# A wait for the last weight block ahead of the first row gather, in an eight-core encoder block with a PEER feed-forward

### What is the reference?

```python
h = x + merged @ w_out                       # merged: neighbourhood, pool and memory branches, gated
hn = rms_norm(h, ffn_norm_g)
q = (hn @ peer_w_q)                          # 8 heads x 2 x 128
s = einsum('bthpd,hpnd->bthpn', q, sub_keys) # scores against 2 x 128 keys a head
s1, i1 = top_k(s[..., 0, :], 16); s2, i2 = top_k(s[..., 1, :], 16)
top_s, pos = top_k(s1[:, None] + s2[None, :], 16)
eidx = (i1 * 128 + i2) at pos                # 16 experts a head and token, of 16384
g = softmax(top_s)
u_sel, v_sel = u[eidx], v[eidx]              # two rows of 1024 f32 each
a = gelu(einsum('btd,bthkd->bthk', hn, u_sel))
h = h + einsum('bthk,bthkd->btd', g * a, v_sel)
```

### What does the change do?

GpSimd gets one more wait, ahead of the loop over the picks. It is for the semaphore of the last weight block (expert3, load 21, ring buffer 3) at its full count, 16 for each load that this buffer has had: one from each DMA engine. Nothing else differs; the waits inside the loop stay, and `early_pick` is inside the loop.

```diff
     half = TOPK // 2
+    last = LOADS - 1
+    pool.wait_ge(sem["w_loaded"][last % RING], 16 * (last // RING + 1))
     for j in range(PICKS):
         if j == PICKS - APART:
             step(pool.tensor_copy(mem["latef"], mem["expert"][:, PICKS - APART:PICKS]))
```

### Where does the old version spend its time?

One profiled execution on the slowest core, in us unless ns is written; L12 is line 12 of the kernel. 1 busy time (PEld: TensorE's weight loads), 2 busy tenths in 40 slices (PEclk: granted clock), 3 DMA queues, 4 the chain that ended last, 5 costly groups with the idle time before them and its releaser, 6 DMA issues.

```text
span 359.6 us, 3318 instructions; the slowest of 8 cores (356.7 to 359.6 us)
## 1 busy us (share of the span) xinstructions
PE 251.9 (70%) x1168; PEld 100.2 (28%) x1168; DVE 175.4 (49%) x474; ACT 58.5 (16%) x157; POOL 116.5 (32%) x147
## 2 busy tenths in 40 slices
PE   6999789999994958686466652556660836666665
PEld 2555444644841535453000010100100200100011
DVE  1252224232302112999444459944469844645355
ACT  3144101334030001213000030000210100300001
POOL 2049924200000000753443441264431443457200
PEclk9999999999999899878855565585555785555558
DMA  7999999999999999999999999999999999999992
GB/s 179 333 330 331 326 333 341 331 318 344 341 341 348 330 336 340 337 343 333 335 348 345 344 332 329 321 346 343 329 334 346 335 346 341 335 331 343 324 319 108
DMA packets 15049, 117.30 MB, mean 326 GB/s; under 512 B 1845, under 2 KB 2614, under 8 KB 4026
## 3 DMA queue, kind: packets, MB, share of 16 engines
q0 software_dynamic: 9552, 67.11, 54.9%
q1 hardware_dynamic: 5336, 49.95, 41.8%
q10 hardware_dynamic: 146, 0.04, 0.0%
HBM read 116.84 MB, written 0.26 MB: 326 GB/s over the span
## 4 chain that ended last, share of the span: by engine, by line
DMA 63%; PE 23%; DVE 7%; issue 4%; POOL 3%; SPq 0%; ACT 0%; DVEq 0%
DMA ring<-in_uv,expert 40%; DMA ring<-in_w 23%; PE bank L519 5%; PE bank L247 4%; PE bank L177 4%; POOL ring L828 3%; PE bank L166 2%; PE bank L377 2%; PE bank L183 2%; PE bank L468 1%; PE bank L389 1%; DVE ring L1104 1%; DVE eq L1039 1%; DVE eq L1043 1%; PE bank L156 1%
## 5 line engine op out<-in xcount | busy, mean ns | idle before, releaser
L519 PE MATMUL bank<-ring,select 128*64 128x512 f32 x248 | 106.5, 977 | 81.1 <-DVE select L1112 81.1
L828 POOL DMA_INDIRECT ring<-in_uv,expert x62 | 71.7, 1157 | 169.1 <-PE bank L519 92.9
L1104 DVE CUSTOM_DVE_ANT_0 ring<-ring,hn 128x1024 f32<-128x1024 f32 x64 | 78.2, 1225 | 70.7 <-DMA ring<-in_uv,expert 70.5
L519 PEld LDWEIGHTS bank<-ring,select 128*64 128x64 f32 x248 | 18.8, 193 | 168.2 <-DVE select L1112 163.1
L708 ACT ACTIVATE gelu<-dot 128x1 f32<-128x1 f32 x64 | 13.0, 203 | 166.4 <-DVE dot L1104 166.3
L247 PE MATMUL bank<-ring,xs 128*64 128x512 f32 x96 | 21.9, 597 | 2.6 <-DMA ring<-in_w 2.6
L468 PE MATMUL bank<-ring,hgT 128*64 128x256 f32 x128 | 17.9, 438 | 4.8 <-DMA ring<-in_w 4.8
L1112 DVE TENSOR_SCALAR select<-both_halves,gelu,share 128x64 f32<-128x64 f32 x62 | 20.0, 322 | 0.4 <-ACT gelu L708 0.3
L177 PE MATMUL bank<-ring,xg 128*128 128x512 f32 x32 | 16.8, 668 | 0.2 <-DMA ring<-in_w 0.2
L257 PE MATMUL bank<-ring,memnT 128*128 128x512 f32 x32 | 14.2, 595 | 1.0 <-DVE memnT L856 1.0
L468 PEld LDWEIGHTS bank<-ring,hgT 128*64 128x64 f32 x128 | 10.9, 158 | 10.9 <-issue 4.1
(11 more groups left out here) (225 smaller groups left out, 264.3 us busy)
## 6 DMA issues: line engine op xcount, KB each, us to landing
ring<-in_w SPq DMA_DIRECT2D x20, 2048.0 KB, 33.0
ring<-in_w SPq DMA_DIRECT2D x2, 1024.0 KB, 13.6
ring<-in_w SPq DMA_DIRECT2D x3, 512.0 KB, 9.3
mem<-in_mem SPq DMA_DIRECT2D x1, 1024.0 KB, 17.8
keysT<-in_keysT SPq DMA_DIRECT2D x1, 1024.0 KB, 33.5
ring<-in_uv,expert POOLq DMA_INDIRECT x62, 30.1
xT<-in_xT SPq DMA_DIRECT2D x4, 192.0 KB, 7.3
ring<-in_w SPq DMA_DIRECT2D x2, 256.0 KB, 3.9
```

The source lines that it names most:

```text
L519: last = pe.matmul(bank[7][half * T:(half + 1) * T, :], mem["select"][:, j % NSEL, :], v_row(j)[:, half], start=(j == 0), stop=False, skip ...
L828: pool.indirect_dma_start(out=gather_buffer(mem, j), out_offset=None, in_=io["uv"], in_offset=bass.IndirectOffsetOnAxis(ap=mem["expert"][: ...
L1104: dve.tensor_tensor_reduce(out=u, in0=u, in1=mem["hn"], scale=1.0, scalar=0.0, op0=ALU.mult, op1=ALU.add, accum_out=mem["dot"][:, j:j + 1] ...
```

### What were the times without the change?

| | |
|---|---|
| median of 3 runs | 361.28 us |
| profiled execution, its own time | 361.74 us |
| its span, slowest core (core 6) | 359.6 us |
| spans of the 8 cores | 356.7 to 359.6 us |
| mean granted TensorE clock of the cores | 0.756 to 0.771 |
| busy: PE, DVE, POOL, ACT | 70%, 49%, 32%, 16% |
| DMA: moved, mean rate over the span | 117.30 MB, 326 GB/s |
| of it gathers (q0); weights and inputs (q1) | 67.11 MB, 54.9% of 16 engines' span; 49.95 MB, 41.8% |
| chain that ended last: DMA; PE; DVE; POOL | 63%; 23%; 7%; 3% |

### What was expected?

The prediction took the DMA engines to bound the kernel from 122 us on. Idle terms of 1.3, 1.5, 0.8 and 0.4 us summed to 4.0 on 361.3, giving 365.3 us; it then predicted 365.2, range 363.3 to 367.8.

### What happened to the run time?

Run time went up by 2.0%.

The changed kernel takes 368.78 us (median of 4 runs, 368.18 to 369.88) against 361.27 us before: 7.5 us more, a ratio of 1.020 with a 95% interval of 1.0164 to 1.0235. The whole interval lies above 1, so the change makes the kernel slower; whether by less or by more than 2% it leaves open. The forecast was 4.0 us. (The ratios are estimated from the single runs and so differ a little from the quotients of the medians.)

What follows compares the result with a forecast made beforehand.

Steps and rivals of the forecast that it cites:

- the direction: Whole kernel: the change makes it slower; chances 0.53 slower by over 1%, 0.43 within 1%, 0.04 faster by over 1%.
- The DMA engines bound the kernel, and the order of the transfers costs nothing.: From 122 us to the end: DMA engines fully busy at about 340 GB/s; reordering weights and gathers adds no time.
- The last block lands near 156.7 us.: Weights after expert1: without gathers sharing the engines, some 4.2 MB land in about 12.4 us after 144.3, near 156.7.
- GpSimd's issue 1.3 us, completion and start 1.5 us.: Between last weight block and first gather's rows: idle of 1.3 us for the issue, 1.5 us for completion and start.
- The engines do not finish together, which adds perhaps 0.4 us.: At the last weight block: waiting for all engines, which finish unevenly, adds perhaps 0.4 us.
- The second gather follows late, 0.8 us.: After the first gather: the second is issued 3.9 us later, the first fills 3.1, leaving 0.8 us idle.
- VectorE's later selection and dot products add nothing.: VectorE: second selection moves from 154.5 to about 160, first dot product from 165.4 to about 171, with nothing added.
- a way to end not slower: Queues after the gap: delayed gathers give back 1.9 us lost waiting for buffers (190 us at 0.99), so 363.4 us.

### Why was the prediction wrong: the direction held, the size of the drain did not?

The main cause of the slowdown: the wait empties all 16 DMA engines in a kernel that they bound, and nearly every transfer that they do not make in that time comes at the end. Over the eight cores the rate between 148 and 180 us fell from 338 to 245 GB/s, which is 8.8 us of transfers; 7.5 us of it appear in the time. Of the 8.8 us, 2.7 are lost while the engines run dry one by one, 3.5 while all are empty and 2.6 in the restart. With the same wait placed behind six issued gathers the kernel took 360.76 us against 360.49, so the wait itself is free. With an added drain 100 us later instead of the new wait it took 367.11 us against 360.55, so the loss does not need this place.

Step by step:

- "The DMA engines bound the kernel, and the order of the transfers costs nothing." Held. With 3 us of small GpSimd operations put between the wait and the first gather the kernel took 3.4 us more (4.2 when each kernel is compared with its own kernel before), so the empty time counts in full; the wait behind six gathers cost 0.3 us with an interval around zero.
- "The last block lands near 156.7 us." It was complete at 155.5 on the slowest core, 1.2 us sooner.
- "GpSimd's issue 1.3 us, completion and start 1.5 us." The instruction took 1.29 us. Between the last weight bytes at 155.2 us and the first gathered rows at 158.6 on the slowest core lie 3.4 us where 2.8 were forecast (3.5 in the mean of the eight cores): 0.9 us pass between the block's completion and the start of the instruction alone.
- "The engines do not finish together, which adds perhaps 0.4 us." This is the step that failed. The share of busy engines falls from 0.88 to 0.06 between 148 and 156 us on the slowest core, and 2.8 us of transfers are lost in that fall up to the last bytes (2.7 in the mean of the eight cores), seven times the forecast. The row that was read for it, a share of 0.28 in one microsecond at the end of the kernel before, was one sample out of a slope: the windows of 2 us there have shares of 0.88, 0.67, 0.38 and 0.07 from 348 to 356 us on core 6. A slope of 6 us from full to nothing is about 3 us in the mean, so the end of the kernel before did hold the right size. The Trainium skill says in "DMA: Bandwidth & Descriptors", section "Why a DMA increments its semaphore by 16 and not by 1", that a DMA runs on up to 16 engines that finish independently and that only the full count means that all data has landed. The trace agrees: the 16 increments for the last block came between 149.3 and 155.5 us, and GpSimd's first gather started only after the last of them.
- Missing from the sum, and the second miss: the slow start. On the slowest core the engines behind the empty stretch are 0.96 to 1.00 busy and yet move 270, 279 and 311 GB/s in three stretches of 5 us, against 338 before. Over the eight cores the restart lacks 2.6 us of transfers; 1.0 of it is the late second gather of the next step, and about 1.6 us is this lower rate.
- "The second gather follows late, 0.8 us." Held in the trace: in the first 5 us of the restart the engines stand idle 1.0 us in the mean of the eight cores. With the small operations for the second pick (the early picks) moved ahead of the wait they are not idle there, and the restart lacks 1.4 us instead of 2.6. In the time this is not resolved: that kernel took 367.91 us, 0.9 us less by the bare medians and 0.1 us less when each is compared with its own kernel before; in its profiled execution the fall and the empty stretch were 0.7 us longer together.
- "VectorE's later selection and dot products add nothing." Held: the times came as forecast (159.8 and 170.7 us), and with the early picks ahead of the wait, which put the selection back to 155.3, no more than 0.9 us was gained.
- Also missing, with the other sign: over the eight cores 8.8 us of transfers lack in those 32 us, while their spans grew by 7.0 us in the mean and the time by 7.5. The rest is won back at the end of the kernel, where the engines run out more sharply. In the last 20 us before the last gathered bytes they stand idle 3.1 us before and 1.9 us after (20 us less the packets' busy time, mean of the eight cores), and the completions of the last gather spread over 5.7 us before and 3.1 us after. With the wait behind six gathers, where nothing ran empty, the idle time there is 3.1 us as before; with the drain in the middle of the gathers it is 1.6. That fits a drain that takes away the lead of the early engines, so that less is lost a second time. It is read from the traces; no run isolates it.

So the terms of the sum against the eight cores' means: engines that end one by one 0.4 forecast, 2.7 measured; the empty stretch 2.8 and 3.5; the second gather 0.8 and 1.0; the slow start nothing and 1.6; the end of the kernel nothing and 1.3 given back. That is 4.0 against 7.5 us. (The sum gives 365.3 us, the last line of the prediction 365.2.)

The forecast had named a way to end not slower, that slack behind the gap gives 1.9 us back. That is not far from the 1.3 us, but by luck: it was to come from the waits for buffers later on, and it came from the sharper end of the kernel.

What stays open is why busy engines move less behind a restart. It is not the pace of the issues: with the second gather 1.6 us behind the first instead of 3.9, the eight cores still moved 298 GB/s at a share of 1.00 from 165 to 170 us, where the kernel before has 334. It is not the seam with the weights either, since the drain in the middle of the gathers is followed by 315 and 290 GB/s from 260 to 265 and from 265 to 270 us (mean of the eight cores). In each of these kernels all eight cores restart within 4 us of each other, so a cause in one core and a cause in what the cores share are not told apart.

### What carries over to other kernels?

In a kernel bound by its DMA engines, do not wait for a transfer to be complete on all engines before issuing the next unless something else is queued meanwhile: here one such drain cost 6.6 to 7.5 us at two quite different places, while the same wait behind six issued gathers (up to 6 MB) cost nothing measurable. Price a drain by three terms, not by latency alone: half of the spread with which the engines finish (here 2.4 to 3.0 us), the empty stretch (3.5 to 3.9 us), and a slow start (1.4 to 1.6 us, and more where the second transfer follows late). The spread is read from the fall of the DMA share at the end of the kernel, as a whole slope and not at one sample.

### What did the runs show of the hardware that was not expected?

- The 16 completions of a 2 MB block, 6.2 us of transfers, come up to 6 us apart: for the last block of the changed kernel 4.0 to 6.2 us, by core. The lead of the early engines builds up while queues stay full: on its slowest core the spread is 3.0 us for a block complete at 32 us and 6.6 us for one complete at 150 us, by then a whole block. Behind a drain it is small again: in the kernel with a drain in the middle of the gathers, the completions of a gather on the slowest core spread over 4.8 us just before the drain and 1.5 us just behind it.
- Idle time of the early engines costs time although the late ones never stop. With the wait on the block before the last, the share of busy engines on the slowest core never fell below 0.55 in windows of 2 us, and the kernel still lost 2.9 us.
- A restart of gathers is slow for some 15 us: 286 and 306 GB/s at a share near 1.0 from 165 to 175 us in the changed kernel and 327 from 175 to 180 (mean of the eight cores), against 342 to 344 from 180 us on.
